# Router product in three column groups, three modulated tiles on GpSimd, routing weights behind the selection, and a wait before the next layer's slab

### What is the reference?

```python
def hier_moe(h, wg, bg, we, be, e_gate, e_up, e_down):
    t = h.reshape(b * n, d)
    glog = (t @ wg + bg)                      # 4 groups
    _, gidx = lax.top_k(glog, 1)
    gp = sum(softmax(glog) * one_hot(gidx))
    elog = (t @ we + be).reshape(-1, 4, 4)    # 16 experts
    elog_g = einsum('tge,tg->te', elog, gsel)
    ev, ei = lax.top_k(elog_g, 2)
    ew = softmax(ev) * gp
    combine = einsum('tk,tke->te', ew, one_hot(gidx * 4 + ei))
    act = silu(t @ e_gate) * (t @ e_up) * combine
    return act @ e_down

# per layer
h = rms_norm(x, n2) * (1 + sc2) + sh2
x = x + g2 * hier_moe(h, ...)
```

### What was edited?

It does five things. The router product is issued as three matmuls a tile, one for each 128 tokens, each into 32 output partitions of its own, so the logits come as 96x128; one copy and one transpose replace the 32x384 copy and three transposes. GpSimd makes the modulated tiles 1, 4 and 6, ScalarE the other five. In the routing on VectorE the setup of row0 moves ahead of the wait for the logits, and the selection (sel) and the destinations come ahead of the softmax weights. A signal rows_in is given on ScalarE once the rows are read back and scaled, and SyncE waits for it before it loads the next layer's first slab. (The line in `of` names another placeholder and issues nothing.)

```diff
--- before.py
+++ after.py
@@ -153,7 +153,7 @@
         self.here[name, key] = self.last
 
     def of(self, name, key):
-        return self.known.get((name, key), ("dummy", 1)) if not self.known else self.known[name, key]
+        return self.known.get((name, key), ("eps", 1)) if not self.known else self.known[name, key]
 
 
 def program(nc, A, known):
@@ -409,6 +409,7 @@
             return freed_by(("mod", l, i)) if (l, i) < (0, TURNED) else made("mod_summed", ("ready", l, i))
 
 
+        POOL_H2 = (1, 4, 6)
         FILL_STEPS = {3: (0, 1, 2, 3, 5), 2: (0, 2, 4)}
 
         FILL_READ = {3: (2, 4), 2: (3,)}
@@ -486,6 +487,9 @@
 
             for i in range(4):
                 step(V.memset(rt[:, 392 + i:393 + i], float(4 - i)))
+            step(V.tensor_reduce(left, con[:, TRI:TRI + P], AX, ALU.add))
+            for t in range(TT):
+                step(V.tensor_scalar(row0[:, t:t + 1], left, 2.0, float(2 * T + 2 - 2 * P - 2 * P * t), ALU.mult, ALU.add))
             ve.wait_ge(*full(("r", l)))
             V.tensor_tensor(L, held(("r", l))[:, 0:TT * 32].rearrange("p (t n) -> p t n", t=TT)[:, :, LEFT:32],
                             par[:, l, RB:RB + NG + NE].unsqueeze(1).broadcast_to([P, TT, NG + NE]), ALU.add).then_inc(*frees(("r", l)))
@@ -509,6 +513,13 @@
             step(V.tensor_tensor(w4[0], w4[5], b4(w1[3]), ALU.is_equal))
             first_of(w4[6], w4[0], w4[2], w1[1])
 
+            sel = rt[:, 0:TT * NE].rearrange("p (t g e) -> p t g e", t=TT, g=NG)
+            step(V.tensor_tensor(w4[5], w4[4], w4[6], ALU.add))
+            V.tensor_tensor(sel, w4[1].unsqueeze(3).broadcast_to([P, TT, NG, EG]), w4[5].unsqueeze(2).broadcast_to([P, TT, NG, EG]),
+                            ALU.mult).then_inc(*signal("sel", l))
+            step(V.tensor_tensor(w16, w4[1].unsqueeze(3).broadcast_to([P, TT, NG, EG]), w4[6].unsqueeze(2).broadcast_to([P, TT, NG, EG]), ALU.mult))
+            step(V.tensor_tensor(dests[:, :, :], row0.unsqueeze(2).broadcast_to([P, TT, NE]),
+                                 rt[:, 340:388].rearrange("p (t n) -> p t n", t=TT), ALU.subtract))
             ve.wait_ge(*made("gexp", l))
             step(V.tensor_reduce(w1[4], ge, AX, ALU.add))
             step(V.reciprocal(w1[5], w1[4]))
@@ -518,16 +529,6 @@
             step(V.tensor_tensor(w1[8], w1[7], w1[5], ALU.mult))
             step(V.tensor_tensor(w1[9], w1[8], ee, ALU.mult))
 
-            sel = rt[:, 0:TT * NE].rearrange("p (t g e) -> p t g e", t=TT, g=NG)
-            step(V.tensor_tensor(w4[5], w4[4], w4[6], ALU.add))
-            V.tensor_tensor(sel, w4[1].unsqueeze(3).broadcast_to([P, TT, NG, EG]), w4[5].unsqueeze(2).broadcast_to([P, TT, NG, EG]),
-                            ALU.mult).then_inc(*signal("sel", l))
-            step(V.tensor_reduce(left, con[:, TRI:TRI + P], AX, ALU.add))
-            for t in range(TT):
-                step(V.tensor_scalar(row0[:, t:t + 1], left, 2.0, float(2 * T + 2 - 2 * P - 2 * P * t), ALU.mult, ALU.add))
-            step(V.tensor_tensor(w16, w4[1].unsqueeze(3).broadcast_to([P, TT, NG, EG]), w4[6].unsqueeze(2).broadcast_to([P, TT, NG, EG]), ALU.mult))
-            step(V.tensor_tensor(dests[:, :, :], row0.unsqueeze(2).broadcast_to([P, TT, NE]),
-                                 rt[:, 340:388].rearrange("p (t n) -> p t n", t=TT), ALU.subtract))
             step(V.memset(idx[:, :], 2 * T))
             step(V.tensor_tensor(w4[4], w4[4], b4(w1[8]), ALU.mult))
             step(V.tensor_tensor(w4[6], w4[6], b4(w1[9]), ALU.mult))
@@ -740,6 +741,7 @@
             weights_back(PAIRS - 1)
             turned(PAIRS - 1)
             rows_first()
+            nc.scalar.activation(rt[:, 397:398], eps[:, 0:1], ACT.Copy).then_inc(*signal("rows_in", l))
             rows_out(PAIRS - 1)
 
         def dve_short(ve, l):
@@ -902,6 +904,8 @@
             for p in range(PAIRS):
                 nc.scalar.activation(rt[:, 396:397], eps[:, 0:1], ACT.Copy).then_inc(*signal("rows_out", (l, p)))
                 sc.wait_ge(*made("rows_out", (l, p)))
+            nc.scalar.activation(rt[:, 397:398], eps[:, 0:1], ACT.Copy).then_inc(*signal("rows_in", l))
+            sc.wait_ge(*made("rows_in", l))
             for e in range(NE):
                 for f in range(FT):
                     key = ("eg", l, e, f)
@@ -1364,9 +1368,11 @@
                 ps, reader = take(key)
                 pe.wait_ge(*reader)
                 for k in range(KT):
-                    pe.wait_ge(*made("h2_ready", (l, k)))
+                    pe.wait_ge(*made("h2_pool" if k in POOL_H2 else "h2_ready", (l, k)))
                     c = RW + k * (NG + NE) - LEFT
-                    mm = nc.tensor.matmul(ps[0:32, 0:T], lhsT=par[:, l, c:c + 32], rhs=hT[:, k, :], start=(k == 0), stop=(k == KT - 1))
+                    for t in range(TT):
+                        mm = nc.tensor.matmul(ps[32 * t:32 * t + 32, 0:P], lhsT=par[:, l, c:c + 32], rhs=hT[:, k, t * P:(t + 1) * P],
+                                              start=(k == 0), stop=(k == KT - 1))
                 mm.then_inc(*fills(key))
 
                 for t in range(TT):
@@ -1375,8 +1381,7 @@
                         ps, reader = take(key)
                         pe.wait_ge(*reader)
                         pe.wait_ge(*freed_by(("rl", l)))
-                        for i in range(TT):
-                            mm = nc.tensor.transpose(ps[:, i * 32:(i + 1) * 32], squares[0:32, 0, i * P:(i + 1) * P], con[0:32, IDN:IDN + 32])
+                        mm = nc.tensor.transpose(ps[:, 0:32 * TT], squares[0:32 * TT, 0, 0:P], con[0:32 * TT, IDN:IDN + 32 * TT])
                         mm.then_inc(*fills(key))
                     for g in range(2):
                         key = ("ht", l, t, g)
@@ -1683,12 +1688,14 @@
                 sc.wait_ge(*full(("out", l, KT - 1)))
                 squares_x(l, 2)
                 for k in range(KT):
+                    if k in POOL_H2:
+                        continue
                     sc.wait_ge(*made("scaled", (l, k)))
                     for g, a, b in GROUPS:
                         ins = nc.scalar.activation(hT[:, k, a:b], tmp[:, k, a:b], ACT.Identity, scale=gain[:, 1, k, g:g + 1], bias=mod[:, l, 3 * KT + k, g:g + 1])
                     ins.then_inc(*signal("h2_ready", (l, k)))
                 sc.wait_ge(*full(("rl", l)))
-                nc.scalar.activation(squares[0:32, 0, :], held(("rl", l))[0:32, 0:T], ACT.Copy).then_inc(*frees(("rl", l)))
+                nc.scalar.activation(squares[0:32 * TT, 0, 0:P], held(("rl", l))[0:32 * TT, 0:P], ACT.Copy).then_inc(*frees(("rl", l)))
                 sc.wait_ge(*made("glog", l))
                 nc.scalar.activation(rt[:, 128:128 + TT * NG], rt[:, 112:112 + TT * NG], ACT.Exp).then_inc(*signal("gexp", l))
                 sc.wait_ge(*made("ediff", l))
@@ -2089,6 +2096,11 @@
                     po.wait_ge(*freed_by(("qc", l, hh, 1)))
                     for _ in decay_steps(G, po, l, hh, tt, prev, slice(HD, P), 0, 1, "b", step):
                         pass
+                for k in POOL_H2:
+                    po.wait_ge(*made("scaled", (l, k)))
+                    for g, a, b in GROUPS:
+                        ins = G.tensor_scalar(hT[:, k, a:b], tmp[:, k, a:b], gain[:, 1, k, g:g + 1], mod[:, l, 3 * KT + k, g:g + 1], ALU.mult, ALU.add)
+                    ins.then_inc(*signal("h2_pool", (l, k)))
                 po.wait_ge(dma_blank, 16 * TT * (l + 1))
                 for p in range(SENT):
                     po.wait_ge(*made("indexed", (l, p)))
@@ -2116,6 +2128,8 @@
                             sp.wait_ge(*made("mod_summed", (pl, int(pn[1:]))))
                     else:
                         sp.wait_ge(*full(closing[replaced]))
+                if l and name == MIXER[0][0]:
+                    sp.wait_ge(*made("rows_in", l - 1))
                 if name == EXPERT_SLABS[0]:
                     sp.wait_ge(*made("oc_sum", (l, 1)))
                     sp.dma_start(A["new_s"][l], Sout[:, :, :]).then_inc(dma_out, 16)
```

### What does the profiler show before the change?

The page is one execution under the profiler, slowest core; times in us unless marked ns, Lnnn a source line. Parts: engine busy times, 40 slices in busy tenths (PEclk is TensorE's granted clock), DMA queues, the critical chain, the costliest instruction groups (busy, mean ns, idle before and its releaser), DMA issues.

```text
span 1735.3 us, 25338 instructions
## 1 busy us (share of the span) xinstructions
PE 1617.6 (93%) x10042; PEld 918.4 (53%) x10042; DVE 813.2 (47%) x1820; ACT 444.5 (26%) x1030; POOL 254.3 (15%) x334
## 2 busy tenths in 40 slices
PE   5999999999999989999879999999998997999987
PEld 2655655655555545544356565565555554545444
DVE  2455647677665630101245584657775553010104
ACT  2245513322310131111112662232332003111102
POOL 0010107527300000000001001442560000000000
PEclk8999999999999989999989999999999998999999
DMA  9353033161354729999922601412415662699993
GB/s 390 137 204 152 32 120 147 45 248 50 133 222 186 296 80 406 428 428 427 409 86 76 221 2 56 194 50 106 187 50 224 242 247 92 259 414 428 428 427 148
DMA packets 31583, 367.75 MB, mean 212 GB/s; under 512 B 4441, under 2 KB 5849, under 8 KB 8033
## 3 DMA queue, kind: packets, MB, share of 16 engines
q1 hardware_dynamic: 26592, 341.30, 48.3%
q0 software_dynamic: 3104, 12.13, 2.0%
q10 hardware_dynamic: 1760, 12.59, 1.8%
HBM read 358.72 MB, written 15.25 MB: 215 GB/s over the span
## 4 chain that ended last, share of the span: by engine, by line
PE 82%; DMA 8%; DVE 5%; issue 3%; ACT 2%; SPq 0%; DVEq 0%; ACTq 0%
PE bank L990 45%; PE bank L584 11%; PE bank L555 4%; DMA sb_slabs<-in_W 4%; PE bank L613 4%; PE bank L1117 3%; PE bank L1289 2%; DMA sb_arena<-in_W 2%; PE bank L1236 2%; PE bank L1219 1%; DMA sb_arena<-ybuf 1%; PE bank L1056 1%; PE bank L639 1%; PE bank L1369 1%; DVE sb_arena L449 1%
## 5 line engine op out<-in xcount | busy, mean ns | idle before, releaser
L990 PE MATMUL bank<-sb_arena,sb_slabs 128*128 128x384 f32 (+1 forms) x1960 | 663.1, 495 | 5.1 <-ACT sb_arena L1671 5.1
L990 PEld LDWEIGHTS bank<-sb_arena,sb_slabs 128*128 128x128 f32 x1960 | 369.2, 191 | 258.0 <-issue 21.2
L1753 DVE SCALAR_TENSOR_TENSOR sb_arena<-sb_slabs,sb_arena 128x1024 f32<-128x1024 f32 x136 | 166.5, 1224 | 43.5 <-DMA sb_arena<-cond_rows 19.5
L584 PE MATMUL bank<-sb_arena 128*64 128x512 f32 x512 | 115.8, 608 | 5.0 <-DMA sb_arena<-in_W 4.6
L2096 POOL DMA_INDIRECT ybuf<-sb_tmp,sb_idx x12 | 11.9, 992 | 720.7 <-ACT sb_arena L705 720.7
L584 PE MATMUL bank<-sb_slabs,sb_arena 128*64 128x512 f32 x512 | 112.4, 594 | 4.0 <-DMA sb_slabs<-in_W 4.0
L555 PEld LDWEIGHTS bank<-sb_arena 128*128 128x128 f32 x768 | 91.0, 199 | 18.1 <-issue 11.4
L555 PE MATMUL bank<-sb_arena 128*128 128x128 f32 x768 | 94.1, 285 | 6.4 <-DVE sb_arena L757 6.4
L1729 DVE RECIPROCAL sb_arena<-sb_arena 128x384 f32<-128x384 f32 x22 | 56.1, 2550 | 88.1 <-ACT sb_arena L1442 88.1
L444 POOL TENSOR_TENSOR sb_arena<-sb_arena 64x256 f32<-64x256 f32 x84 | 70.3, 837 | 184.9 <-ACT sb_arena L1611 97.8
L1629 ACT ACTIVATE sb_arena<-sb_arena 64x256 f32<-64x256 f32 x168 | 71.0, 423 | 77.8 <-DVE sb_arena L449 70.9
(11 more groups left out here) (231 smaller groups left out, 1789.3 us busy)
## 6 DMA issues: line engine op xcount, KB each, us to landing
sb_slabs<-in_W SPq DMA_DIRECT2D x108, 2048.0 KB, 12.9
sb_arena<-in_W SPq DMA_DIRECT2D x48, 2048.0 KB, 19.0
ybuf<-in_W POOLq DMA_DIRECT2D x6, 1024.0 KB, 8.5
sb_slabs<-in_W SPq DMA_DIRECT2D x6, 1024.0 KB, 8.7
sb_arena<-cond_rows ACTq DMA_DIRECT2D x6, 1024.0 KB, 9.4
sb_arena<-ybuf ACTq DMA_DIRECT2D x6, 1024.0 KB, 16.2
sb_slabs<-in_W SPq DMA_DIRECT2D x2, 1152.0 KB, 9.1
sb_xT<-in_xT SPq DMA_DIRECT2D x1, 1536.0 KB, 11.1
```

The costliest lines, as they stand in the source:

```text
L584: mm = nc.tensor.matmul(ps[half, :], lhsT=hg[:, k, half], rhs=w[i][:, k, :], start=(k == 0), stop=(k == KT - 1))
L990: mm = nc.tensor.matmul(out, lhsT=w, rhs=a, start=(i == 0), stop=(i == n - 1))
L1753: V.scalar_tensor_tensor(cond_scratch(stage), w[:, c, :], 1.0, cond_all(stage)[:, g * D:(g + 1) * D], ALU.mult, ALU.mult, accum_out=mod[:, ...
```

### How long did it take before?

| quantity | value |
|---|---|
| time, median of 3 | 1738.53 us (1737.92 to 1739.11) |
| profiled execution | 1737.24 us, span 1735.3 us, mean granted clock 0.971 |
| PE busy | 1617.6 us (93%) |
| DVE busy | 813.2 us (47%) |
| ACT busy | 444.5 us (26%) |
| POOL busy | 254.3 us (15%) |
| chain that ended last | PE 82%; DMA 8%; DVE 5%; issue 3%; ACT 2% |
| DMA over the span | 212 GB/s mean; 428 GB/s in the slices of the expert stages |

### What did the forecast say?

It took as bounds each layer's router, where ScalarE feeds TensorE's product, and layer 0's end, where TensorE awaits rows from ybuf. About 8 us plus 6 us made 14 us saved, so 1724.5 us, range 1718 to 1733.

### Faster or slower?

Run time went down by 0.92%.

The changed kernel takes 1722.17 us, median of three runs (1721.81 to 1722.76), against 1738.53 us: 16.4 us less, ratio 0.9908 with a 95% interval of 0.9894 to 0.9921. The profiled execution went from a span of 1735.3 us to 1720.3 us, 15.0 us less.

What follows compares the result with a forecast made beforehand.

Steps and rivals of the forecast that it cites:

- The product follows its tiles and ends 3 us earlier: Router of each layer: with GpSimd making three of eight tiles, the product keeps pace with them, ending about 3 us earlier.
- the column groups overlap: Router product: column groups of 32 run at once, judged from 54 matmuls of 96 columns in 1.49 us, 28 ns each.
- A GpSimd tile costs 1.2 us: Router's modulated tiles: about 1.2 us each on GpSimd, estimated from its 64x256 product of 837 ns.
- Copy and transpose, 0.3 us a layer: Behind the router product: the smaller copy and the single transpose give 0.3 us.
- Setup and weights off the chain, 0.8 us a layer: Routing on VectorE: four setup operations leave the chain, 0.53 us plus about 0.3; weights hide behind the rank product.
- 4.1 us a layer, 8.2 us for both: Router total: product, copy, transpose and setup gains together, about 4.1 us a layer, 8.2 us for both layers.
- The expert stream shifts with the router: Experts behind the router: refills can't start before the first pair is read, so the stream moves with the router.
- The rows' read shares the engines with the next layer's slabs, 6 us: End of layer 0: holding back the next layer's first slabs speeds the ybuf read TensorE awaits for 7.46 us; 6 us.
- The other side it named: Router: column groups run one after another at low clock, costing 3 us a layer; rows gain nothing; 1743 us; slower 0.02.

### Why was the prediction right?

The main cause is two gains of about equal size that add: the router, 7.6 us when the wait was taken out of the changed kernel, and the wait before the next layer's slab, 7.9 us between those two kernels and 6.5 us when it was put into the kernel before alone. The forecast said 1724.5 us, from 8.2 us for the router and 6 us for the rows; 1722.17 us were measured, 16.4 us less than before. Both mechanisms were right; one size came out too large, the other too small, and the two misses partly cancel.

**The product follows its tiles and ends 3 us earlier: right.** From the start of the norm ahead of it (ScalarE's first instruction there) to the end of the product it took 16.65 us before and 13.42 us after in layer 0. The forecast put this down to two steps that work together, and so it is. With the column groups but all tiles on ScalarE this distance was 15.98 us; with GpSimd's tiles but the 384 column product it was 16.2 us, and the product itself took 8.00 us though ScalarE was done in 4.54. Each alone is worth 0.4 to 0.7 us there, both together 3.2 us, since each takes away one of two limits of nearly equal height: 7.14 us of ScalarE beside 7.34 us of TensorE. In layer 1 neither alone is worth anything (15.94 us before, 16.00 and 15.95 us with one of them) and both give 3.6 us (12.34). That the column groups overlap, which the forecast read off another product, shows in the times at the granted clock of 0.50: the records of the wide product started 0.64 us apart there, the three grouped records in the place of one took 0.24 us (30 records in 2.40 us).

**A GpSimd tile costs 1.2 us: a little too much.** It was read from a product of two tensors; the scaling of a 384 column tile took 0.98 us (1.96 us for two), ScalarE's 0.89 to 0.91 us. The Trainium skill, "GPSIMD Engine Reference", section "Engine selection", has GpSimd about two times slower than VectorE where an operation has two tensor inputs, and roughly at line rate with one. The trace agrees that one input is the cheap case: 560 ns for a 256 column record here, against 838 ns for the 64x256 product of two. The factor of two for two inputs it does not bear out: two products of this shape that GpSimd makes in 837 and 833 ns take VectorE 609 and 789 ns.

**Copy and transpose, 0.3 us a layer: up to 0.2 us.** The copy fell from 0.48 to 0.27 us. From the product's end to the first logits on VectorE it took 1.43 us before and 1.30 us after in layer 0, and 1.93 us in layer 1, where the block of transposes ahead of that of the logits took 1.80 us, not 1.09, at the low clock. Up to the first logits the router's head gained 3.36 us in layer 0 and 3.10 us in layer 1, for the 3.3 us forecast.

**Setup and weights off the chain, 0.8 us a layer: the term that was mis-sized.** It is right up to the first pick matrix: from the first logits it took 10.37 us before and 9.50 us after. But the gain is mostly lost again before the experts. The new order brings the ranking product forward by more than the pick matrices, so TensorE stands 4.18 us between the two instead of 3.29 us (4.26 instead of 3.09 us in layer 1). In both kernels the gather begins at a granted clock of 0.50, the level of 1.2 GHz. The clock came back 4.3 us into the gather before and 5.3 us into it after, and the gather ran 8.14 us instead of 7.66, in layer 1 8.56 instead of 7.67. From the first logits to the first pair of experts 0.38 us and 0.01 us were left of the 0.8 us. The shorter product is not the reason: with the product wide again, and the clock back inside it, the gathers took 8.40 and 8.32 us. All six traces with the new order of the routing have gathers of 8.00 to 8.56 us behind waits of 3.8 to 4.5 us, both traces with the old order 7.55 to 7.78 us behind 3.1 to 3.3 us. The old order inside the changed kernel was not run, so the order as the cause rests on this comparison, and what rules the clock's return was not shown.

**4.1 us a layer, 8.2 us for both: 3.7 and 3.1 us in the two profiles.** From norm to first pair it took 37.96 us before and 34.22 us after in layer 0, 37.07 and 33.96 us in layer 1, 6.85 us less together. These distances differ between traces of the same form: the sum over both layers was 75.0 us in both kernels with the old router, and 66.6 to 68.2 us in the four traces with the whole new one. The gain of 6.9 to 8.5 us holds the 7.6 us that the times gave.

**The expert stream shifts with the router: right.** TensorE came to the last pair's down product of layer 0 2.2 us earlier where it had begun the experts 1.4 us earlier, and in layer 1 18.4 us earlier where it had begun 18.9 us earlier. The waits for slabs did not swallow the gain.

**The rows' read shares the engines with the next layer's slabs, 6 us: right, and the wait was worth more.** The last third of the rows landed 25.1 us after its issue before and 18.8 us after; without the wait in the changed kernel 26.3 us. TensorE's wait fell by 6.28 us (7.46 to 1.18). The forecast's way to its 6 us was looser than its result. It took 16.2 us, the median of six reads of 1 MB, for the time of the whole read, and 7.3 us for what the rows need alone; they landed after 18.8 us even with the two slabs held back, because the last expert slabs still moved beside them (4.3 MB on SyncE's queue in that time). The landing came 6.3 us earlier, and TensorE's wait shrank by as much.

The shorter wait brought 1.5 us more that the forecast left out. After 7.46 us of standing the granted clock of the adding back was 0.88 over 871 to 883 us; after 1.18 us it was 1.00 over 862 to 873 us, and from the first of these matmuls to the norm it took 11.68 us, not 13.22. The Trainium skill, "DMA: Bandwidth & Descriptors", section "Queues, rings and completion order", states that each engine goes round robin between the queues that it has work for, a packet at a time. The trace agrees as far as the sharing goes: between the issue and the last landing the engines moved 10.6 MB before and 7.4 MB after, for 3.1 MB of rows in both. The order of the packets no run here shows.

**What looked like more gain and was none.** Layer 0's end shrank by 11.2 us in the profiles (36.77 us from the last down product to the next layer's first product, 25.58 us after). 3.4 us of that are the pause inside the norm's product with the low clock behind it, which the changed kernel has in its final norm instead. In the kernel before with only the wait added, the pause stayed in layer 0 although the wait was gone. In all eight traces it stands in layer 0 where the router product is wide and in the final norm where it is in groups, so it goes with the program's form and not with the wait. With it the two products of the norm take 6.8 to 8.7 us, without it 4.0 to 4.4 us. What the engine waits for there was not shown.

The sum of these distances: 6.85 us for the routers, 6.28 us for the wait, 1.54 us for the adding back, 14.7 us of the 15.0 us between the two profiled spans. By this sum the forecast had 1.4 us too much at the router and 1.8 us too little at the rows; by the times of the separate kernels 0.6 us too much and 1.9 us too little. That its total came within 2.4 us of the measured gain owes a part to this cancelling. The other side it named, groups one behind the other and 3 us a layer slower, did not come about.

### What carries over to other kernels?

Where two engines with nearly equal times feed each other, price the change of both: here the column groups alone and GpSimd's help alone moved the product's end by 0 to 0.7 us, and both together by 3.2 to 3.6 us. A step taken out of a chain on one engine is worth what arrives at the next long stage: 0.9 us were gained up to the pick matrices and 0 to 0.4 us at the experts. A short read on the critical path that shares the transfer engines with prefetches is worth an ordering wait, if what is held back is needed later than it then lands: two slabs of 2 MB held back cost nothing that the traces show (the next layer's first product waits 1.54 us for VectorE in both kernels) and gave 6.5 to 7.9 us. And before a gain is put down to a cause from two traces, look for the same idle time at another place of the program.

### What did the hardware show beyond that?

A TensorE pause of 1.6 to 2.4 us with no releaser stands inside the norm's product in every trace, at one of two places, and with the low clock behind it costs about 3 to 5 us. A product brought forward can be paid back by the clock behind it: with the ranking product earlier, TensorE waited 3.8 to 4.5 us ahead of the gather instead of 3.1 to 3.3, the granted clock returned 5.3 us into it instead of 4.3, and the gather took 8.0 to 8.6 us instead of 7.6 to 7.8. And executions of one kernel differ by up to 8.9 us (1715.4 to 1724.2 us for five of the changed kernel); the changed kernel without its wait had a median of 1724.8 us over five times on one chip and of 1729.5 us over six on another, while the kernel before differed by 0.2 us between the two.
